# Attention's gate and softmax division put together and inverted on ScalarE

### Which function is being tuned?

```python
h = einsum('btd,de->bte', x, w_in) + b_in          # q, k, v, g, ... are slices of h
s = einsum('brqhd,brakhd->bhrqak', q_blk, k_blk) * scale
s = where(in_win, s + bias, -inf)
p = softmax(s)
o = einsum('bhrqak,brakhd->brqhd', p, v_blk)
o_a = o * silu(g_a)                                # silu(g) = g / (1 + exp(-g))
```

### What does the change do?

ScalarE takes E = exp(-(g + b)) from the gate's PSUM bank and VectorE copies g + b out of it. VectorE then forms the denominator times (1 + E) in one pass and the numerator times (g + b) in another; ScalarE inverts the first as exp(-ln(.)), after the Q eviction of the next unit; VectorE multiplies the two. Tanh, ScalarE's Identity of the gate, VectorE's reciprocals and its product of the gate, and GpSimd's product are no longer there. PV's buffer is released by the two VectorE passes that read it. The buffers EG (2) and HG (2) take the place of TG (3) and HG (1).

```diff
@@ -282,7 +283,8 @@
                 if i == 0 and u in (2, 3):
                     e.wait_ge(S["vx1" if u == 2 else "vx2"], 16 * 16)
                 if i == 0 and u >= 2:
-                    e.wait_ge(S["fin"], u - 1)
+                    e.wait_ge(S["vden"], u - 1)
+                    e.wait_ge(S["vnum"], u - 1)
                 c = 0
                 for x, kt in enumerate(STEPS[i]):
                     q0, w = KT_Q[kt][0] * 16, kt_w(kt)
...
@@ -393,7 +396,8 @@
                 d, g, h, local = unit(n)
                 e.wait_ge(S["vke"], n + 1)
                 if n == 0:
-                    e.wait_ge(S["fin"], 16)
+                    e.wait_ge(S["vden"], 16)
+                    e.wait_ge(S["vnum"], 16)
                 else:
                     e.wait_ge(S["aket"], n)
                 for m in range(4):
...
@@ -542,14 +546,19 @@
                     e.wait_ge(S["sc"], 3 * (u - 1))
                 e.activation(out=QT[u % 2][:, :], in_=PR[qbank[u]][:, :], func=AF.Identity, bias=cc(C_QA + u // 4)).then_inc(S["qev"], 1)
 
-            def tanh(u):
+
+            def egate(u):
                 e.wait_ge(S["ag"], u + 1)
-                if u >= 3:
-                    e.wait_ge(S["gpr"], u - 2)
-                e.activation(out=TG[u % 3][:, :], in_=PR[gbank[u]][:, :], func=AF.Tanh, scale=0.5, bias=dc(D_HGA + u // 4)).then_inc(S["tnh"], 1)
-                if u > 0:
-                    e.wait_ge(S["vgt"], u)
-                e.activation(out=HG[:, :], in_=PR[gbank[u]][:, :], func=AF.Identity, scale=0.5, bias=dc(D_HGA + u // 4)).then_inc(S["agh"], 1)
+                if u >= 2:
+                    e.wait_ge(S["vden"], u - 1)
+                e.activation(out=EG[u % 2][:, :], in_=PR[gbank[u]][:, :], func=AF.Exp, scale=-1.0, bias=dc(D_NGA + u // 4)).then_inc(S["aeg"], 1)
+
+
+            def invert(u):
+                e.wait_ge(S["vden"], u + 1)
+                e.activation(out=RB[u % 2][:, :], in_=RB[u % 2][:, :], func=AF.Ln).then_inc(S["aln"], 1)
+                e.wait_ge(S["aln"], u + 1)
+                e.activation(out=RB[u % 2][:, :], in_=RB[u % 2][:, :], func=AF.Exp, scale=-1.0).then_inc(S["arc"], 1)
 
             def pexp(u, i):
                 x = 3 * u + i
...
@@ -566,12 +575,14 @@
                 hp, j = u // 4, u % 4
                 pexp(u, 0)
                 if u == 0:
-                    tanh(0)
+                    egate(0)
                 for i in range(nk_of(u)):
                     kevac(hp + 1, j + i)
                 pexp(u, 1)
                 if u < 15:
                     qevac(u + 1)
+                if u > 0:
+                    invert(u - 1)
                 t = tab_of(u)
                 new = (u == 0 or tab_of(u - 1) != t) and t + 1 < 12
                 if new:
...
@@ -582,7 +593,7 @@
                 if new:
                     table(t + 1, 1)
                 if u < 15:
-                    tanh(u + 1)
+                    egate(u + 1)
 
 
             e.wait_ge(S["der"], 1)
...
@@ -683,6 +694,8 @@
             for n in range(-2, 20):
                 z, u, o = n + 2, n + 1, n - 1
                 fgate(z)
+                if z == 0:
+                    invert(15)
                 if n >= 0:
                     ket(n)
                 if u >= 0:
...
@@ -751,10 +764,14 @@
                 c = (t // 2 * 4 + 3 * (t % 2)) * 512
                 e.tensor_tensor(out=VX[:, c:c + 512], in0=PR[t % 2][:, :], in1=BVA[:, :], op=ALU.add).then_inc(S["vva"], 1)
 
-            def gate(u):
-                e.wait_ge(S["agh"], u + 1)
-                e.scalar_tensor_tensor(out=TG[u % 3][:, :], in0=TG[u % 3][:, :], scalar=1.0, in1=HG[:, :],
-                                       op0=ALU.add, op1=ALU.mult).then_inc(S["vgt"], 1)
+            def gcopy(u):
+                e.wait_ge(S["aeg"], u + 1)
+                if u == 0:
+                    e.wait_ge(S["vva"], 20)
+                if u >= 2:
+                    e.wait_ge(S["fin"], u - 1)
+                e.tensor_scalar(out=HG[u % 2][:, :], in0=PR[gbank[u]][:, :], scalar1=cc(C_GA + u // 4), scalar2=None,
+                                op0=ALU.add).then_inc(S["vhg"], 1)
 
             def mult(u, i):
                 x = 3 * u + i
...
@@ -775,40 +792,43 @@
                 else:
                     e.tensor_tensor(out=p[:, :, 0:496], in0=px[:, :, 0:496], in1=tab[:, :, 400:896], op=ALU.mult).then_inc(sig, 1)
 
-            def recip(u, q):
-                if q == 0:
-                    e.wait_ge(S["pv"], 3 * (u + 1))
-                    if u >= 2:
-                        e.wait_ge(S["fin"], u - 1)
-                c = slice(256 * q, 256 * q + 256)
-                e.reciprocal(out=RB[u % 2][:, c], in_=PV[u % 2][:, 1, c]).then_inc(S["rec"], 1)
+
+            def denom(u):
+                e.wait_ge(S["pv"], 3 * (u + 1))
+                e.wait_ge(S["aeg"], u + 1)
+                if u >= 2:
+                    e.wait_ge(S["fin"], u - 1)
+                e.scalar_tensor_tensor(out=RB[u % 2][:, :], in0=EG[u % 2][:, :], scalar=1.0, in1=PV[u % 2][:, 1, :],
+                                       op0=ALU.add, op1=ALU.mult).then_inc(S["vden"], 1)
+
+            def numer(u):
+                e.wait_ge(S["vhg"], u + 1)
+                e.tensor_tensor(out=HG[u % 2][:, :], in0=PV[u % 2][:, 0, :], in1=HG[u % 2][:, :], op=ALU.mult).then_inc(S["vnum"], 1)
 
             def final(u):
                 hp, j = u // 4, JO[u % 4]
-                e.wait_ge(S["gpr"], u + 1)
-                e.wait_ge(S["pv"], 3 * (u + 1))
+                e.wait_ge(S["arc"], u + 1)
+                e.wait_ge(S["vnum"], u + 1)
                 e.tensor_tensor(out=OA[:, hp, :].rearrange("p (r c) -> p r c", c=64)[:, :, 16 * j:16 * j + 16],
-                                in0=PV[u % 2][:, 0, :].rearrange("p (r c) -> p r c", c=16),
+                                in0=HG[u % 2][:, :].rearrange("p (r c) -> p r c", c=16),
                                 in1=RB[u % 2][:, :].rearrange("p (r c) -> p r c", c=16), op=ALU.mult).then_inc(S["fin"], 1)
 
             for u in range(16):
                 mult(u, 0)
                 if u == 0:
-                    gate(0)
-                if u >= 2:
-                    final(u - 2)
+                    gcopy(0)
                 if u >= 1:
-                    recip(u - 1, 0)
+                    denom(u - 1)
+                    numer(u - 1)
                 mult(u, 1)
+                mult(u, 2)
                 if u >= 1:
-                    recip(u - 1, 1)
-                mult(u, 2)
+                    final(u - 1)
                 if u < 15:
-                    gate(u + 1)
-
-            final(14)
-            recip(15, 0)
-            recip(15, 1)
+                    gcopy(u + 1)
+
+            denom(15)
+            numer(15)
 
 
             e.wait_ge(S["pv"], 48)
...
@@ -1033,17 +1053,14 @@
             loadw(3, win, 1536, "wg")
             e.memset(VX[:, 40 * 512:], 1.0).then_inc(S["ipool"], 1)
 
-            def grr(u):
-                e.wait_ge(S["rec"], 2 * (u + 1))
-                e.wait_ge(S["vgt"], u + 1)
-                e.tensor_tensor(out=RB[u % 2][:, :], in0=TG[u % 3][:, :], in1=RB[u % 2][:, :], op=ALU.mult).then_inc(S["gpr"], 1)
-
             for u in range(16):
 
                 if u == 1:
+                    e.wait_ge(S["pv"], 3)
                     loadx(0, 0, 256, "xg0l")
                     loadx(5, 256, 512, "xg5h")
                 if u == 2:
+                    e.wait_ge(S["pv"], 6)
                     e.wait_ge(S["av"], 20)
                     loadw(0, win, 3584, "wi")
                 if u == 11:
```

More of the change, by code:

```diff
@@ L28 @@
 NCST = 456
-D_NZ, D_NG, D_HGA, D_LB, D_NOML, D_ONE, D_RE, D_LE, D_OML = 0, 8, 12, 16, 24, 32, 33, 34, 36
+D_NZ, D_NG, D_NGA, D_LB, D_NOML, D_ONE, D_RE, D_LE, D_OML = 0, 8, 12, 16, 24, 32, 33, 34, 36
 KT_Q = {0: (0, 4), 1: (0, 8), 2: (0, 12), 3: (5, 16), 4: (9, 20), 5: (13, 24), 6: (17, 28), 7: (21, 32), 8: (25, 32), 9: (29, 32)}
@@ L125, in build_nc @@
     tg_at = pos[0] + 4096
-    TG = [A(f"tg{i}", [128, 512], F32) for i in range(3)]
+    EG = [A(f"eg{i}", [128, 512], F32) for i in range(2)]
+    HG = [A("hg0", [128, 512], F32)]
     T16 = [A(f"t16{i}", [128, 2, TW], BF16) for i in range(2)]
@@ L131, in build_nc @@
     RB = [A(f"rb{i}", [128, 512], F32) for i in range(2)]
-    HG = A("hg", [128, 512], F32)
+    HG.append(A("hg1", [128, 512], F32))
     XS = [A(f"xs{i}", [128, 8, 2, 128], BF16, at=vt_at + 4096 * i) for i in range(3)]
@@ L178, in build_nc @@
              "ini ipool der lbe lbs lb1 lb2 "
-             "axs av ak aq ag sc pv kev qev tnh agh exa exb exc tabx vva vgt mula mulb mulc rec fin gpr "
+             "axs av ak aq ag sc pv kev qev aeg vhg exa exb exc tabx vva mula mulb mulc vden vnum aln arc fin "
              "pz pq pvh pg pT pA pKV pO pSS pY "
@@ L208, in _ @@
             nb = [0]
-            rel = [None, None]
+            rel = [(), ()]
             def ring():
@@ L213, in ring @@
                 nb[0] += 1
-                if rel[b] is not None:
```

(18 more changed lines are left out.)

### What does the profiler show before the change?

The page is one execution under the profiler, slowest core; times in us unless marked ns, Lnnn a source line. Parts: engine busy times, 40 slices in busy tenths (PEclk is TensorE's granted clock), DMA queues, the critical chain, the costliest instruction groups (busy, mean ns, idle before and its releaser), DMA issues.

```text
span 640.2 us, 11777 instructions; the slowest of 8 cores (637.2 to 640.2 us)
## 1 busy us (share of the span) xinstructions
PE 504.4 (79%) x3488; PEld 241.2 (38%) x3488; DVE 445.0 (69%) x768; ACT 415.6 (65%) x695; POOL 170.0 (27%) x142
## 2 busy tenths in 40 slices
PE   0789699899897577899999985577799899887771
PEld 0335254545444333344444442233343434333220
DVE  1223059898989966787888785568878888877451
ACT  2335487786886635678878875578868787864422
POOL 6000004212212330002111211001104645636466
PEclk9989999999999969999999996788999999989896
DMA  9999949521226590000000008200301122132322
GB/s 130 159 187 185 192 123 179 80 106 58 98 76 125 69 129 2 0 2 2 2 2 2 2 17 145 38 0 2 112 21 67 67 102 96 70 118 78 131 99 99
DMA packets 29662, 50.80 MB, mean 79 GB/s; under 512 B 1440, under 2 KB 23584, under 8 KB 29472
## 3 DMA queue, kind: packets, MB, share of 16 engines
q0 software_dynamic: 19808, 17.83, 20.4%
q1 hardware_dynamic: 9792, 32.22, 14.9%
HBM read 56.86 MB, written 8.39 MB: 102 GB/s over the span
## 4 chain that ended last, share of the span: by engine, by line
PE 35%; ACT 19%; DVE 18%; issue 15%; DMA 6%; POOL 4%; DVEq 1%; another core or an unknown queue 1%; ACTq 1%; POOLq 0%; SPq 0%
PE pr L220 11%; PE ps L220 11%; DMA xt<-xT 5%; PE pv L453 5%; DVE rb L784 3%; ACT x L598 3%; ACT x L596 2%; DVE y L841 2%; ACT sig L600 2%; ACT x L602 2%; DVE p L776 2%; ACT px L560 2%; ACT lnb L680 2%; DVE ke L868 1%; DVE p L770 1%
## 5 line engine op out<-in xcount | busy, mean ns | idle before, releaser
L220 PE MATMUL ps<-xt,w 128*128 128x512 bf16 x576 | 150.5, 408 | 0.0
L220 PE MATMUL pr<-xt,w 128*128 128x512 bf16 x384 | 91.5, 384 | 4.6 <-DMA w<-w_in 4.5
L220 PEld LDWEIGHTS ps<-xt,w 128*128 128x128 bf16 x576 | 56.8, 104 | 65.2 <-issue 19.6
L1039 POOL TENSOR_TENSOR rb<-tg,rb 128x512 f32<-128x512 f32 x16 | 29.6, 1851 | 185.6 <-DVE rb L784 185.6
L596 ACT ACTIVATE x<-ps,der 128x512 f32<-128x512 f32 x40 | 27.5, 687 | 70.7 <-PE ps L220 58.6
L1084 POOL TENSOR_TENSOR s<-yr,cm 128x384 bf16<-128x384 f32 x32 | 26.5, 827 | 142.0 <-DVE yr L915 142.0
L1097 POOL TENSOR_TENSOR lnb<-lnb,lnp 128x1024 f32<-128x1024 f32 x16 | 37.6, 2352 | 75.7 <-ACT lnb L680 75.7
L220 PE MATMUL pr<-w,xs 128*128 128x512 bf16 x160 | 38.9, 408 | 22.2 <-DMA w<-w_in 17.9
L784 DVE RECIPROCAL rb<-pv 128x256 f32<-128x256 f32 x32 | 55.8, 1745 | 0.0
L220 PEld LDWEIGHTS pr<-xt,w 128*128 128x128 bf16 x384 | 34.5, 98 | 45.8 <-issue 9.7
L560 ACT ACTIVATE px<-ps 128x928 f32<-128x928 f32 (+1 forms) x48 | 46.5, 969 | 8.0 <-PE ps L270 8.0
(11 more groups left out here) (108 smaller groups left out, 1020.1 us busy)
## 6 DMA issues: line engine op xcount, KB each, us to landing
stg<-tab SPq DMA_DIRECT2D x12, 896.0 KB, 5.4
w<-w_in POOLq DMA_DIRECT2D x8, 1024.0 KB, 15.1
lnb<-xN SPq DMA_DIRECT2D x16, 512.0 KB, 3.4
out<-lnb SPq DMA_DIRECT2D x16, 512.0 KB, 2.7
xt<-xT POOLq DMA_DIRECT2D x4, 1024.0 KB, 29.9
xt<-xT POOLq DMA_DIRECT2D x4, 512.0 KB, 9.7
w<-w_out POOLq DMA_DIRECT2D x2, 1024.0 KB, 13.9
vx<-vx SPq DMA_DIRECT2D x16, 120.0 KB
```

The costliest lines, as they stand in the source:

```text
L220: ins = e.matmul(out, lhsT=lhs(k), rhs=rhs(k), start=(k == 0), stop=(k == 7))
L1039: e.tensor_tensor(out=RB[u % 2][:, :], in0=TG[u % 3][:, :], in1=RB[u % 2][:, :], op=ALU.mult).then_inc(S["gpr"], 1)
```

### How long did it take before?

| | |
|---|---|
| median of 3 runs (lowest, highest) | 644.01 us (643.4, 646.92) |
| the profiled execution | 641.79 us, span 640.2 us |
| busy, share of the span | PE 79%, DVE 69%, ACT 65%, POOL 27% |
| reciprocals of the denominator, L784 | 55.8 us, 32 of 1745 ns |
| GpSimd's product, L1039 | 29.6 us, 16 of 1851 ns |
| exponentials of the scores, L560 | 46.5 us, 48 of 969 ns |
| products with the table, L770 | 28.1 us, 32 of 877 ns |

### Faster or slower?

Slower: a run takes 0.88% more time than it did.

The changed kernel takes 650.19 us (median, 649.93 to 651.98) against 644.55 us before in the same comparison: ratio 1.0088, 95% interval 1.0056 to 1.012. It is slower by 0.9%, though VectorE lost 40 us of work and GpSimd 29. In some executions, of any kernel, the cores of one die run at a lower granted clock and take longer: the medians given here count them, the ratios leave them out.

A forecast was written before the change was run, and what follows sets the result against it. It took a closed chain across the engines, not VectorE, to bound twelve of attention's sixteen units: 10 us lost in units 1 to 11, 3 us won back behind them, sum +7 us, so 651 us, range 645.5 to 656.5.

The forecast's parts named there:

- The two passes were priced at 1.4 us: Attention, ScalarE between Q eviction and third exponential: the inversion's logarithm and exponential stand on the chain, adding 1.4 us a unit.
- Freeing VectorE is worth about 0.5 us a unit: Attention's chain: without reciprocals ahead of the third product, the period falls from 9.12 to 8.64 us.
- ScalarE's Identity of the gate gives nothing: Attention, ScalarE: the removed Identity stood where ScalarE waits for the K block afterwards, so its removal gains nothing.
- Ten us lost in units 1 to 11, three won behind them: Attention: units 1 to 11 lose nearly 1 us each, 10 in sum; last four units and tail give 3 back.
- The load of ScalarE's function table for the logarithm only moves: ScalarE: the table load that the logarithm needs only changes place; no gain or loss was counted.
- The rival that VectorE's full queue paces every unit: Attention: VectorE's queue, 91 to 97% full, sets the period; shrinking it gives about 638 us; chance of faster 0.08.

### Why was the prediction right?

**The outcome.** The forecast was 651 us, slower, with a range of 645.5 to 656.5; 650.19 was measured, against 644.55 before. The main cause is the one named. Each unit of attention is a closed chain from its third exponential on ScalarE to the next unit's (a period), and the change put the inversion's two passes, a logarithm and an exponential, on it, 1.25 us by the timeline. With the two passes moved into ScalarE's wait ahead of the K eviction (its copy of a K block out of PSUM), all work kept, eight consecutive periods, those of units 4 to 11, took 72.02 us instead of 81.94, 1.24 us less each, and the kernel 634.13 us (0.9878 of before) instead of being 0.9% slower than before. With them left out altogether it was no faster (635.25 us).

**The two passes were priced at 1.4 us,** from the start of a logarithm of the next stage to the end of the exponential behind it (0.82 + 0.64 is 1.46). They took 1.25: the exponential starts 0.71 us after the logarithm, and the next instruction, which does not wait for its result, 0.54 us after that.

**Freeing VectorE is worth about 0.5 us a unit.** Near in size (0.2 to 0.8 us a unit, 0.42 in the mean), wrong in its reason, and that the number held is in part luck. The step that failed is that the third product, VectorE's multiplication of the third exponential with the bias table, was held by the reciprocal alone, read off the first unit's period of 8.64 us, the one with no reciprocal ahead of it. That unit has no product of GpSimd's beside it either. With the reciprocals alone taken out, the product started 0.5 us earlier but was stretched from 1.12 to 1.75 us by GpSimd's, and the period rose from 9.12 to 9.28 us; with GpSimd's alone taken out the period stayed at 9.12; with both out it was 8.71. Over eight periods that is +0.99, 0.00 and -3.38 us, so freeing VectorE of the reciprocals alone gains nothing in these units. The change takes both away, so it had this gain: with the inversion as the timeline has it, 75.40 - 3.38 + 8 x 1.25 = 82.02 us, and its eight periods took 81.94 (81.75 but for a stretch of low clock on one core).

The traces fit VectorE's product standing still until GpSimd's had ended: without the reciprocals it ended 1.04 to 1.06 us after GpSimd's in all of 104 cases, wherever GpSimd's began. The Trainium skill, page "SBUF — State Buffer", section "Who interferes with whom", says that a VectorE instruction with two SBUF inputs contends with a GpSimd instruction that reads SBUF, that the port pair which they share is an exclusive lock, and that issue order decides who blocks. By that rule the reciprocals and GpSimd's product had to be looked at together, and the traces agree.

**ScalarE's Identity of the gate gives nothing,** the forecast said, since ScalarE waits for the K block behind it. That is borne out: the kernel before without reciprocals and GpSimd's product keeps the tangent, the Identity and the gate's product, and has the 72.02 us of the changed kernel with its inversion moved, which has none of them.

**Ten us lost in units 1 to 11, three won behind them.** The eleven periods cost 113.62 - 102.94 = 10.68 us. Of that, eleven inversions less the gain above make some 9.5 (the two cores without a disturbance there took 112.36 and 112.54 us); the rest is a loss of about 1.6 us (2.0 on one) in one or two of these periods on the other six cores, which on the core looked at is a stretch with a granted clock of 0.52. The forecast had no such term. The last four periods and the tail gave 3.31 + 1.05 = 4.36 us, not 3: VectorE, which had been 97% busy there, was the limit, as was said: without the reciprocals alone the same two stretches took 39.87 us in place of 42.90. Even there the inversion's place costs something: with it moved, the last four periods took 28.34 us in place of 31.38. The two errors, 0.7 us too little lost and 1.4 too little won, nearly cancel. That the spans differ by 6.66 us, so near to the 7 forecast, holds 0.79 us from ahead of attention's first third exponential, within what kernels with the same code there differ by; the medians differ by 5.64 us.

**The load of ScalarE's function table for the logarithm only moves,** said the forecast. It went away. The trace of before has two loads of 1.28 us, one at the start and one ahead of the recurrence's first logarithm; after has only the first. The Trainium skill, page "ScalarE: Activation LUTs", section "Table sets: the hidden batching unit", lists one set with exponential and hyperbolic tangent and another with exponential and logarithm. So without the tangent one set can serve the whole program; the two traces agree. From the recurrence's first activation to the end, where the second load lay, the stretch is shorter by only 0.45 us (406.82 to 406.37). The sixteenth inversion now lies in it, but with all inversions left out it took 406.07, so where the rest of the 1.28 us went stays open.

**The rival that VectorE's full queue paces every unit** (638 us) falls: with its reciprocals gone, VectorE's busy time falls from 71.84 to 49.59 of 80 us on one core, and the periods with one K block were not shorter.

### What carries over to other kernels?

Busy shares of 91% on two engines did not tell what set the period; the start times of one recurring instruction did, and following one period from engine to engine showed where a pass is free and where it costs its full length. Work that moves to a less busy engine belongs where that engine waits: each inversion of 1.25 us cost nothing ahead of the K eviction, and the kernel became 1.2% faster than before instead of 0.9% slower. When an instruction is taken away, look at what its going releases earlier, here GpSimd's product, and at what that will lie beside.

### What did the runs show of the hardware?

- VectorE's product of two SBUF operands, 128x992, took 1.19 us with no product on GpSimd beside it, and 1.75 us when one had started 0.57 us before it. In the kernel without reciprocals the delay ran to GpSimd's end: VectorE's ended 1.04 to 1.06 us after it in 104 cases of 104.
- The other way round it is GpSimd that stands. Before, its product of 128x512 started 0.3 us after VectorE's third product and took 1.95 to 1.98 us instead of 1.27. Cut down to one column it took 0.19 us where it came ahead of VectorE's product and 0.87 or more where it came 0.3 us behind, ending 0.04 us after it. VectorE's two-input product of the gate took 0.69 us in the kernels where GpSimd's product came earlier or was one column, and up to 1.75 before: a part of VectorE's busy time was, by this, standing.
- Taking the reciprocals out of VectorE made the period longer by 0.15 us, because it brought GpSimd's product to lie ahead of the third product.
- With shorter periods, ScalarE waited 0.6 to 4.5 us for the DMA of a table, nearly all of it in period 2, and on the core looked at the granted clock then fell to 0.57, after a window of 4 us in which TensorE was busy 1.97. In the changed kernel the clock fell to 0.52 for seven matmuls without such a wait, after a stretch in which TensorE was busy 2.18 of 3.9 us. What exactly makes it fall was not tried.
